# Reordering the expert stage: half up-groups on TensorE, shifted products and subtractions on VectorE, a new order of splits and fetches on GpSimd

**Profile.** One profiled execution on the slowest core, in us unless ns is written; L12 is line 12 of the kernel. 1 busy time (PEld: TensorE's weight loads), 2 busy tenths in 40 slices (PEclk: granted clock), 3 DMA queues, 4 the chain that ended last, 5 costly groups with the idle time before them and its releaser, 6 DMA issues.

```text
span 3707.1 us, 49546 instructions
## 1 busy us (share of the span) xinstructions
PE 3313.9 (89%) x17534; PEld 2814.9 (76%) x17534; DVE 2527.5 (68%) x5366; ACT 1078.9 (29%) x1628; POOL 1766.4 (48%) x1337
## 2 busy tenths in 40 slices
PE   7999995999987996166379999999999999999999
PEld 6888884566656885165378998998998888888888
DVE  3111103444332799799568999999999899999998
ACT  3111112333331111299522222222222222222221
POOL 0000003331300344300077887888877788788785
PEclk9999997999998998699789999999999999999999
DMA  3222215222224000045798999999999899999997
GB/s 140 92 93 96 93 57 228 72 98 89 92 71 143 14 18 7 14 129 151 220 369 325 378 365 352 375 363 352 379 352 340 331 363 360 356 363 360 357 365 277
DMA packets 338426, 833.96 MB, mean 225 GB/s; under 512 B 25856, under 2 KB 128640, under 8 KB 337024
## 3 DMA queue, kind: packets, MB, share of 16 engines
q0 software_dynamic: 129024, 469.82, 33.8%
q1 hardware_dynamic: 180768, 323.26, 24.9%
q10 hardware_dynamic: 28512, 39.52, 3.0%
HBM read 743.71 MB, written 88.80 MB: 225 GB/s over the span
## 4 chain that ended last, share of the span: by engine, by line
PE 34%; DVE 12%; issue 3%; DMA 1%; POOL 1%; ACT 0%; DVEq 0%; ACTq 0%; SPq 0%
PE exp_vp L1878 17%; PE exp_up L1861 17%; DVE exp_now L1805 8%; DVE exp_acc L1776 1%; DVE exp_up L1762 1%; DVE exp_ring L1798 1%; DMA exp_u_raw<-in_u 1%; DVE exp_am_lo L1767 0%; DMA exp_acc<-scratch_h2T 0%; POOL exp_u_lo L1615 0%; POOL exp_ring L1629 0%; POOL exp_v_lo L1620 0%; DVE exp_now L1801 0%; DVEq L1804 0%; ACT exp_u_hi L1670 0%
## 5 line engine op out<-in xcount | busy, mean ns | idle before, releaser
L1861 PE MATMUL exp_up<-exp_h_hi,exp_u_hi 128*128 128x320 f32 x2048 | 640.2, 313 | 87.4 <-POOL exp_u_lo L1615 55.4
L1629 POOL DMA_INDIRECT exp_ring<-in_u_rows,exp_eid x448 | 423.4, 945 | 467.1 <-DMA exp_eid<-scratch_eid 302.3
L1861 PE MATMUL exp_up<-exp_h_hi,exp_u_lo 128*128 128x320 f32 x2048 | 635.3, 310 | 0.0
L1861 PE MATMUL exp_up<-exp_h_lo,exp_u_hi 128*128 128x320 f32 x2048 | 634.8, 310 | 0.0
L1805 DVE SCALAR_TENSOR_TENSOR exp_now<-exp_ring,exp_dot,exp_now 128x1024 f32<-128x1024 f32 x444 | 570.1, 1284 | 17.4 <-DVE exp_now L1805 0.5
L1798 DVE CUSTOM_DVE_ANT_0 exp_ring<-exp_now,exp_ring 128x1024 f32<-128x1024 f32 x448 | 533.3, 1218 | 1.0 <-ACT exp_now L1741 1.0
L1776 DVE TENSOR_TENSOR exp_acc<-exp_acc,exp_vp 128x512 f32<-128x512 f32 x640 | 436.8, 683 | 127.4 <-PE exp_vp L1878 122.7
L1629 POOL DMA_INDIRECT exp_ring<-in_v,exp_eid x448 | 422.2, 942 | 184.4 <-issue 88.8
L1878 PE MATMUL exp_vp<-exp_v_hi,exp_am_lo 128*128 128x512 f32 x1280 | 506.5, 396 | 0.0
L1878 PE MATMUL exp_vp<-exp_v_hi,exp_am_hi 128*128 128x512 f32 x1280 | 504.9, 394 | 0.0
L1878 PE MATMUL exp_vp<-exp_v_lo,exp_am_hi 128*128 128x512 f32 x1280 | 500.2, 391 | 0.0
(11 more groups left out here) (200 smaller groups left out, 5384.0 us busy)
## 6 DMA issues: line engine op xcount, KB each, us to landing
exp_u_raw<-in_u SPq DMA_DIRECT2D x128, 512.0 KB, 8.4
exp_v_raw<-in_v SPq DMA_DIRECT2D x128, 512.0 KB, 6.6
scratch_gates<-spr_g SPq DMA_DIRECT2D x5, 8192.0 KB, 30.4
exp_gt<-scratch_gates SPq DMA_DIRECT2D x128, 320.0 KB, 6.7
scratch_z<-prj_zo ACTq DMA_DIRECT2D x33, 768.0 KB, 3.5
prj_w_raw<-in_w_in SPq DMA_DIRECT2D x44, 512.0 KB, 4.4
mix_zg<-scratch_z SPq DMA_DIRECT2D x9, 1024.0 KB, 5.2
rt_wq<-in_w_q SPq DMA_DIRECT2D x4, 2048.0 KB, 17.8
```

The lines of the kernel that those rows point to most:

```text
L1629: nc.gpsimd.indirect_dma_start(out=ring[:, n % RING, :], out_offset=None, in_=d["u_rows"] if n < PICKS else d["v"], in_offset=bass.Indirec ...
L1861: last = nc.tensor.matmul(up[:, g, 0:GW], u[a][:, o, k * P:(k + 1) * P], h2[b][:, k, cols(g)], start=(k == 0 and n == 0), stop=(k == KD - ...
```

**Timings so far.**

- time, median of 3 runs: 3709.97 us (3708.88 to 3712.51)
- time of the profiled execution: 3708.88 us
- its span in the trace: 3707.1 us
- first matmul of the expert stage: at 1862.28 us
- busy in the span: PE, PEld, DVE, ACT, POOL: 3313.9, 2814.9, 2527.5, 1078.9, 1766.4 us
- additions to acc (L1776), 640: 436.8 us, 683 ns each
- picks in u rows (L1798), 448: 533.3 us, 1218 ns each
- picks in v rows (L1805), 444: 570.1 us, 1284 ns each
- splits of u and v on GpSimd (L1615, L1620), 256: 618.8 us, 2417 and 2418 ns each

**Computes.**

```python
def peer(h, w_query, sub_keys, expert_u, expert_v):
    ...
        best_s, best_pos = lax.top_k(cand_s, P_TOPK)
        expert = jnp.take_along_axis(cand_i, best_pos, axis=-1)
        gate = jax.nn.softmax(best_s, axis=-1)
        a = jnp.einsum('td,thkd->thk', hb, expert_u[expert]).astype(jnp.float32)
        act = (jax.nn.gelu(a, approximate=False) * gate).astype(hb.dtype)
        return jnp.einsum('thk,thkd->td', act, expert_v[expert])
...
    x = x + peer(h2, w_q, s_keys, e_u, e_v).reshape(B, T, D_MODEL)
```

**Modification.** The change touches only `experts`. TensorE issues the up work of a step in eight halves of four k-blocks, one in each of the ten parts except parts 0 and 5, where it had 3 or 4 k-blocks in every part. VectorE does the product of a part ahead of its addition, and the subtraction `low_am` right behind the addition and ahead of the picks; the product of the last group moves from part 9 to part 0 of the next step, and its subtraction to part 1. The other subtractions go from parts 2, 5 and 7 to 3, 5 and 8, and the picks are spread over the parts by other numbers. ScalarE rounds the second v tile after the gelu of the third group rather than ahead of the gelu of the second. GpSimd does the u split of the next step ahead of the second v split, with the row fetches in groups of 4, 3, 4 and the rest; the wait ahead of the one memset follows the new last split.

```diff
--- before.py
+++ after.py
@@ -1510,9 +1510,9 @@
     START = [sum(PARTS[r % NP_][1] for r in range(p)) for p in range(PHASES + 1)]
     PICKS = START[NP_]
     FIRST = [-(-NQ * n // START[PHASES]) for n in START]
-    BETWEEN = (1, 2, 1, 2, 1, 2, 2, 1, 2, 1)
-    LATE = (0, 0, 2, 2, 2, 2, 2, 2, 2, 1)
-    UPS = 2 * NG * KD
+    BETWEEN = (1, 1, 2, 1, 2, 1, 2, 1, 2, 2)
+    LATE = (0, 0, 2, 2, 2, 2, 2, 2, 2, 2)
+    HALVES = [(m + 1) * 8 // ND - m * 8 // ND for m in range(ND)]
 
     def phase_of(q):
         return max(p for p in range(PHASES) if FIRST[p] <= q)
@@ -1637,21 +1637,21 @@
             for q in range(NQ):
                 ahead = [n + RING for n in picks_of(q)]
                 split_u(2 * q + 1)
-                for n in ahead[0:3]:
+                for n in ahead[0:4]:
                     fetch(n)
                 split_v(2 * q)
-                for n in ahead[3:7]:
-                    fetch(n)
-                split_v(2 * q + 1)
-                for n in ahead[7:9]:
+                for n in ahead[4:7]:
                     fetch(n)
                 if q + 1 < NQ:
                     split_u(2 * q + 2)
-                for n in ahead[9:]:
+                for n in ahead[7:11]:
+                    fetch(n)
+                split_v(2 * q + 1)
+                for n in ahead[11:]:
                     fetch(n)
                 if q == FIRST[NP_ - 1] + 1:
                     pool.wait_ge(now_set, NP_ - 1)
-                    pool.wait_ge(u_lo_ready, 2 * q + 3)
+                    pool.wait_ge(v_lo_ready, 2 * q + 2)
                     nc.gpsimd.memset(own[HS:P, 0, :], 0.0).then_inc(half_zeroed, 1)
                     pool.wait_ge(half_zeroed, 1)
 
@@ -1728,12 +1728,12 @@
                 high_v(2 * q, 2 * half, q)
                 gelu(2 * q, 0)
                 high_am(2 * q, 0, half, 0, q)
-                high_v(2 * q + 1, 2 * half + 1, q)
                 gelu(2 * q, 1)
                 if next_u:
                     high_u(2 * q + 2, 0, q + 1)
                 high_am(2 * q, 1, half, 0, q)
                 gelu(2 * q + 1, 0)
+                high_v(2 * q + 1, 2 * half + 1, q)
                 high_am(2 * q + 1, 0, half, 1, q)
 
             high_u(0, 0, 0)
@@ -1815,52 +1815,54 @@
             for q in range(NQ):
                 left = list(picks_of(q))
                 for m in range(ND):
-                    if q:
-                        add(q, m)
-                    if m == 2:
+                    if m == 0 and q:
+                        product(2 * q - 1, 1)
+                    elif m == 2:
                         product(2 * q, 0)
                     elif m == 4:
                         product(2 * q, 1)
                     elif m == 7:
                         product(2 * q + 1, 0)
-                    elif m == 9:
-                        product(2 * q + 1, 1)
+                    if q:
+                        add(q, m)
+                    if m == 1 and q:
+                        low_am(2 * q - 1, 1)
+                    elif m == 3:
+                        low_am(2 * q, 0)
+                    elif m == 5:
+                        low_am(2 * q, 1)
+                    elif m == 8:
+                        low_am(2 * q + 1, 0)
                     if q == FIRST[NP_] and m == 1:
                         weigh()
                     for _ in range((LATE if q in FIRST[1:] else BETWEEN)[m]):
                         if left:
                             pick(left.pop(0))
-                    if m == 0 and q:
-                        low_am(2 * q - 1, 1)
-                    elif m == 2:
-                        low_am(2 * q, 0)
-                    elif m == 5:
-                        low_am(2 * q, 1)
-                    elif m == 7:
-                        low_am(2 * q + 1, 0)
+            product(PK - 1, 1)
             for m in range(ND):
                 add(NQ, m)
-                if m == 0:
+                if m == 1:
                     low_am(PK - 1, 1)
 
         @block.tensor
         def _(pe):
             passes = ((0, 0), (0, 1), (1, 0))
 
-            def up_part(q, w):
-
-                o, g, k = w // (NG * KD), w // KD % NG, w % KD
+            def up_half(q, w):
+
+                o, g, part = w // 4, w // 2 % 2, w % 2
                 j = 2 * q + o
-                if k == 0:
+                if part == 0:
                     if g == 0:
                         pe.wait_ge(u_lo_ready, j + 1)
                     after(pe, am_lo_ready, NG * j + g - 1)
-                if isinstance(q, int) and q == 0 and w < KD:
-                    pe.wait_ge(h2_lo_ready, k + 1)
-                for n, (a, b) in enumerate(passes):
-                    last = nc.tensor.matmul(up[:, g, 0:GW], u[a][:, o, k * P:(k + 1) * P], h2[b][:, k, cols(g)],
-                                            start=(k == 0 and n == 0), stop=(k == KD - 1 and n == 2))
-                if k == KD - 1:
+                for k in range(4 * part, 4 * part + 4):
+                    if isinstance(q, int) and q == 0 and w < 2:
+                        pe.wait_ge(h2_lo_ready, k + 1)
+                    for n, (a, b) in enumerate(passes):
+                        last = nc.tensor.matmul(up[:, g, 0:GW], u[a][:, o, k * P:(k + 1) * P], h2[b][:, k, cols(g)],
+                                                start=(k == 0 and n == 0), stop=(k == KD - 1 and n == 2))
+                if part == 1:
                     last.then_inc(up_ready, 1)
 
             def down_part(q, half, m):
@@ -1880,10 +1882,12 @@
                 last.then_inc(down_ready, 1)
 
             def step(q, half, up_=True, down=True):
+                w = 0
                 for m in range(ND):
                     if up_:
-                        for w in range(UPS * m // ND, UPS * (m + 1) // ND):
-                            up_part(q, w)
+                        for _ in range(HALVES[m]):
+                            up_half(q, w)
+                            w += 1
                     if down:
                         down_part(q, half, m)
```

**Outcome.** The edit cost 1.7% of the run time.

The changed kernel takes 3771.93 us, against 3710.64 us for the kernel before in the same comparison: a ratio of 1.0167 (95% interval 1.0149 to 1.0184). It is slower by 61 us, where 3695 us had been forecast.

What follows compares the result with a forecast made beforehand. The prediction took TensorE to bound the expert stage and only its idle time to be winnable: 11 us from quiet steps and 4 us at turnovers, 3710 - 15 = 3695 us, between 3680 and 3711 us.

Steps and rivals of the forecast that it cites:

- What TensorE bounds: Expert stage: TensorE bounds it; a step without a wait takes 13.97 + 13.90 = 27.87 us, so only idle time can be won.
- The 0.17 us wait per quiet step, 11 us in all: Fourth up-group's wait for the low half of the activations: 0.17 us a step goes, about 63 x 0.17 = 11 us.
- Half of 7.8 us at the turnovers: Second-half turnovers: TensorE idles 7.8 us above the quiet level while ScalarE copies the row accumulator; half, 4 us, goes.
- the bound of about 25 us: Whole change: more than about 25 us cannot come out, since TensorE is busy 195 to 199 of 200 us.
- The step that failed: Expert stage: no matmuls removed, VectorE and GpSimd keep their instructions; only orders and positions move.
- The rival that was named: GpSimd's subtraction awaits ScalarE's late rounding, fetches queue behind; picks 0.5 us late over 64 steps give 3742 us; slower 0.12.
- VectorE has 1.7 us of slack per step: VectorE, busy 181.97 to 187.95 of 200 us, has 1.7 us of slack in a step of 28, making late picks unlikely.

**Why the prediction was wrong.**

The main cause: the change puts the second v split of each step (GpSimd's subtraction that makes the low half of the second v tile) behind four more row fetches and a u split in GpSimd's queue, where fetches wait for VectorE's picks, and the next step's first down part waits for that split. TensorE waited 63.5 us for it in 61 waits. With the split moved ahead of two of those fetches, and nothing else altered, the kernel took 3690.88 us and not 3771.93.

**What TensorE bounds.** The forecast said that a step costs TensorE 13.97 + 13.90 = 27.87 us and that only its idle time can be won. That is right: with GpSimd's order of splits and fetches, and ScalarE's place of the second v rounding, put back (below: the split order put back), quiet steps, those away from the turnovers where the picks change to other tokens, took 27.84 us in both halves of the stage.

**The 0.17 us wait per quiet step, 11 us in all.** The mechanism was right: the up groups' wait for the low half of the activations, 19.9 us in 35 waits on the matmuls before, is gone in the whole change. The size fits the first half of the stage alone. With the split order put back, quiet steps went from 28.04 to 27.84 us there, but from 28.34 to 27.84 in the second half, where the same wait was longer in the kernel before (weight load, start us, us, idle time before it):

```profile
3107.34 0.19 PEld L1861 LDWEIGHTS exp_up<-exp_h_hi,exp_u_hi 128*128 128x128 f32 x1 [0.45 <-DVE exp_am_lo L1767]
```

Over 47 quiet steps the sum went from 1324.8 to 1308.5 us, 16.3 us less, where 0.17 us a step makes 8.

**Half of 7.8 us at the turnovers.** The forecast put the longer idle time of the second half at the turnovers; part of it was in these quiet steps. The seven turnovers with the step behind each went from 413.5 to 404.8 us with the split order put back, 8.7 us less. The gain of an ordinary step, 0.2 us in six of these steps and 0.5 in eight, makes some 5 us of that, so an estimated 3.5 us are the turnovers' own: near the 4 us that were forecast, though how ScalarE's copying made them up was not tested. The sizes of these two terms do not explain the miss: the rest of the change is worth 26 us (3712.62 to 3686.68), more than the 15 forecast, and the bound of about 25 us was reached.

**The step that failed.** The forecast let only orders and positions move, as if a position in GpSimd's queue had no price, because GpSimd is busy only 162.56 of 200 us. A busy share does not tell whether the last piece of a queue is in time, and it leaves out the gaps: 0.30 us between two fetches and 0.16 between a split and a fetch. With them the four splits and 14 fetches of a quiet step fill some 26.6 us of 28.04 before, so GpSimd has little room to catch up after a wait. The margin could be read before: in the kernel before the split of one step ended at 2365.38 us, and the next step's first down part began at 2374.71, a margin of 9.3 us. GpSimd's and TensorE's timelines before (start us, us, engine, line, operation) give them:

```profile
2362.95 2.43 POOL L1620 TENSOR_TENSOR exp_v_lo<-exp_v_raw,exp_v_hi 128x1024 fp32r<-128x1024 f32 x1
```
```profile
2374.71 0.39 PE L1878 MATMUL exp_vp<-exp_v_hi,exp_am_hi 128*128 128x512 f32 x1
```

The change puts four more fetches (1.24 us each from one start to the next, 5.0 us) and a u split (2.43 us) ahead of it, an estimated 7.4 us. The new order of splits alone, in the kernel before, took the margin from 9.3 to 1.7 us, 7.6 less. TensorE's halves and VectorE's order alone, which among other things bring the picks later, took it to 7.0, 2.3 less. Together that is 9.9 us, more than there was. Since the down part starts the additions and picks on which the fetches wait, a late split makes the next split late as well: a quiet step becomes 28.48 us (28.96 in the second half), the length of that loop.

**The rival that was named.** The forecast saw that GpSimd's subtraction and fetches could hold each other up, gave 3742 us for it and thought it unlikely. It had the wrong end of the queue: GpSimd was to stand still for ScalarE's late rounding, with fetches behind it. GpSimd waited for that once, for 3.2 us; it was the split that stood behind the fetches. That it was thought unlikely because VectorE has 1.7 us of slack per step was a wrong comparison: the slack that counted was that of one piece of work against its deadline. The size missed too, for the turnovers were not in it: from the split order put back to the whole change the turnovers went from 404.8 to 441.0 us, and the 47 quiet steps from 1308.5 to 1353.9.

**Alone or together.** Neither part of the change shows this loss by itself. The new split order in the kernel before cost 8 us (3720.66 against 3712.62 us), with quiet steps as before. TensorE's halves and VectorE's order without it won 26 us. Together they lost 61: the later picks and the later split each took from the same margin. With the old spread of the picks in ordinary steps the whole change took 3731.45 us, with quiet steps of 27.86 us in the first half and 28.14 in the second; the turnovers, whose spread was left, stayed at 437.3 us (441.0 in the whole change).

The Trainium skill states, in "Perfetto Trace Analysis", section "Tensor Engine Instruction (MATMUL, LD_WEIGHTS)", that GpSimd's execution queue is strictly first in, first out. The trace agrees: in a quiet step of the whole change the split, whose rounded input was ready at 2388.60 us, began at 2392.54, as the last of the fetches ahead of it ended.

What stays open: how the extra time of each single turnover splits into the wait for the split, the picks held there, and the slower clock after the idle time was not taken apart, nor which of TensorE's and VectorE's moves took the 2.3 us of margin.

**What to carry to other kernels.**

For each piece of work that moves in an engine's queue, find its consumer in the trace of the kernel before and read the margin between its end and that consumer's start; then add up what now stands ahead of it, with the gaps between its pieces and the waits of that work. Work that has a deadline goes ahead of work in the same queue that waits for a third engine, above all where that engine waits for the consumer: the ring turns each delay into a longer step. When a change of several parts comes out slow, put back one part at a time: here the change with one split two fetches earlier was 22 us faster than the kernel before (3690.88 against 3712.62 us).

**What the runs showed of the hardware.**

Row fetches have a price in GpSimd's queue that its busy time does not show in full. A fetch of 128 rows of 4 KB held GpSimd for 0.93 to 0.96 us, and the next one started about 1.24 us after it at the earliest. A fetch held by a pick started 0.27 us after the pick's end.

The clock adds to a wait. After 3.59 us without a matmul at the turnover of step 14, the granted clock was at 0.50 (1.2 GHz) for about 3 us; a half group took 3.20 us instead of 1.75. TensorE's busy time for the same 17534 matmuls was 3327.4 us in the whole change and 3300.2 us with the split order put back. Not all of the 27 us is the clock's: in a quiet step (2366.73 to 2395.20 us), at a granted clock of 1.00, a first down part that had waited took 1.65 us and the later ones 1.39, which over 61 waits would be some 16 us, an estimate. The Trainium skill states, in "TensorE: Matmul & The Clock Gate", section "What's actually happening", that a gate passes a share of the clock's pulses that depends on how busy the engine has been, with the two states of 1.2 and 2.4 GHz; the trace agrees, with 0.50 and 1.00.
